# Where the shared expert's first products stand among the router's steps

## The diff under test

The groups are opened in another order: `sgu 0, 1` comes ahead of `table` and `turn`. The products of `sgu 0, 0` are cut in two: four of eight chunks in layer 0, seven of eight in layer 1, stand ahead of TensorE's wait for the mask, the rest behind the ranks. `sgu 0, 1` follows at once, ahead of the table. `sgu 1, 0` is cut in two halves around the list of items. VectorE's product of the first half's gate and up (`activate_shared(0)`) moves from behind the turns to a place ahead of its wait for the table.

```diff
         g.add("act", l, "sgu", 0, 0)
+        g.add("dve", l, "sgu", 0, 1)
         g.add("dve", l, "table")
         g.add("dve", l, "turn")
-        g.add("dve", l, "sgu", 0, 1)
...
-                def shared_in(f, a):
+                def shared_in(f, a, k0, k1):
-                    dst = group(l, "sgu", f, a)
+                    dst = bank(l, "sgu", f, a)
                     pe.wait_ge(shared_loaded, 32 * (l + 1))
                     w = gu[1 if l else 3]
-                    chain(dst[:, 0:n_tok], [(w[:, a, k, P * f:P * f + P], hT[:, k, 0:n_tok]) for k in range(KC)]).then_inc(psum_full, 1)
+                    for k in range(k0, k1):
+                        ins = nc.tensor.matmul(dst[:, 0:n_tok], w[:, a, k, P * f:P * f + P], hT[:, k, 0:n_tok], start=k == 0, stop=k == KC - 1)
+                    if k1 == KC:
+                        ins.then_inc(psum_full, 1)
...
                 dst = group(l, "rank")
+                group(l, "sgu", 0, 0)
+                ahead_of_rank = KC - 1 if l else KC // 2
+                shared_in(0, 0, 0, ahead_of_rank)
                 pe.wait_ge(mask_ready, l + 1)
...
-                shared_in(0, 0)
+                shared_in(0, 0, ahead_of_rank, KC)
+                group(l, "sgu", 0, 1)
+                shared_in(0, 1, 0, KC)
...
-                shared_in(0, 1)
-
                 dst = group(l, "items")
+                group(l, "sgu", 1, 0)
+                shared_in(1, 0, 0, KC // 2)
                 pe.wait_ge(turn_ready, l + 1)
...
-                shared_in(1, 0)
+                shared_in(1, 0, KC // 2, KC)
...
+                activate_shared(0)
+
                 wait_full(dve, l, "table")
...
-                activate_shared(0)
                 wait_full(dve, l, "items")
```

More of the change, by code:

```diff
@@ L2396, in _, with activate_shared @@
                                     ALU.is_equal, ALU.mult).then_inc(id_ready, 1)
+                def activate_shared(f):
+                    wait_full(dve, l, "sgu", f, 1)
+                    wait_emptied(dve, l, "sgu", f, 0)
+                    V.tensor_tensor(act_s[:, f, 0:n_tok], bank(l, "sgu", f, 1)[:, 0:n_tok], silu_s[:, f, 0:n_tok], ALU.mult)\
+                        .then_inc(emptied["dve"], 1)
+                activate_shared(0)
                 wait_full(dve, l, "table")
```

## What the kernel has to compute

```python
def moe(h, prm):
    ...
    scores = jax.nn.sigmoid((t @ prm["w_router"]).astype(jnp.float32))
    _, idx = lax.top_k(scores + prm["b_router"].astype(jnp.float32), TOP_K)
    sel = jnp.take_along_axis(scores, idx, axis=-1)
    w = sel / jnp.sum(sel, axis=-1, keepdims=True) * ROUTED_SCALE
    ...
    gate = jnp.einsum("td,edf->tef", t, prm["w_gate_e"])
    up = jnp.einsum("td,edf->tef", t, prm["w_up_e"])
    act = jax.nn.silu(gate) * up * comb[..., None].astype(t.dtype)
    routed = jnp.einsum("tef,efd->td", act, prm["w_down_e"])
    shared = (jax.nn.silu(t @ prm["w_gate_s"]) * (t @ prm["w_up_s"])) @ prm["w_down_s"]
    return (routed + shared).reshape(B, N, D)
```

## Where the time went without the edit

| what | us |
|---|---|
| median of 3 runs (1570.68 to 1574.01) | 1572.46 |
| the profiled execution's own time | 1573.15 |
| its span | 1571.4 |
| PE busy | 1465.3 (93%) |
| DVE busy | 947.4 (60%) |
| ACT busy | 617.2 (39%) |
| POOL busy | 323.5 (21%) |

### Profiler output for the unedited kernel

The page is one execution under the profiler, slowest core; times in us unless marked ns, Lnnn a source line. Parts: engine busy times, 40 slices in busy tenths (PEclk is TensorE's granted clock), DMA queues, the critical chain, the costliest instruction groups (busy, mean ns, idle before and its releaser), DMA issues.

```text
span 1571.4 us, 22779 instructions
## 1 busy us (share of the span) xinstructions
PE 1465.3 (93%) x7739; PEld 1045.2 (67%) x7739; DVE 947.4 (60%) x1624; ACT 617.2 (39%) x1049; POOL 323.5 (21%) x392
## 2 busy tenths in 40 slices
PE   5999998899989899999999995999899889999996
PEld 2688575688867756777776754876799775555553
DVE  1777879779986466777777757446656641222222
ACT  2422235333334435565655624433455521111211
POOL 4000000001112002555666536000001021211110
PEclk9999999999999989999999997999999999999998
DMA  9943340265586145999999964516255459999993
GB/s 334 332 153 111 134 161 1 92 218 201 194 300 231 77 196 180 344 365 368 367 367 375 372 225 164 199 33 239 81 187 216 149 208 373 372 414 414 414 416 157
DMA packets 116888, 382.36 MB, mean 243 GB/s; under 512 B 13554, under 2 KB 18114, under 8 KB 98128
## 3 DMA queue, kind: packets, MB, share of 16 engines
q1 hardware_dynamic: 100976, 352.08, 59.3%
q0 software_dynamic: 14480, 26.11, 4.9%
q10 hardware_dynamic: 1360, 3.23, 0.5%
HBM read 382.05 MB, written 21.06 MB: 257 GB/s over the span
## 4 chain that ended last, share of the span: by engine, by line
PE 77%; DVE 10%; DMA 8%; ACT 2%; issue 2%; SPq 1%; ACTq 0%; DVEq 0%; POOL 0%; POOLq 0%
PE ps L1416 8%; PE ps L1836 7%; PE ps L1806 6%; DMA ring<-in_w_up_e 4%; PE ps L1643 4%; PE ps L1645 4%; PE ps L1644 4%; PE ps L1782 4%; PE ps L1781 4%; PE ps L1780 4%; PE ps L1839 3%; PE ps L1769 3%; PE ps L1539 2%; PE ps L1540 2%; PE ps L1541 2%; PE ps L1653 2%
## 5 line engine op out<-in xcount | busy, mean ns | idle before, releaser
L2455 DVE TENSOR_TENSOR ring_lo<-ring,m_lo 128x1024 fp32r<-128x1024 f32 x128 | 156.2, 1223 | 11.8 <-ACT m_lo L1285 2.4
L1285 ACT ACTIVATE m_lo<-ring 128x1024 fp32r<-128x1024 f32 x128 | 135.7, 1063 | 40.6 <-PE ps L1782 30.2
L1643 PE MATMUL ps<-ring_lo,w_hi 128*128 128x512 f32 (+1 forms) x384 | 131.5, 342 | 4.7 <-DVE ring_lo L2245 4.5
L2034 DVE SCALAR_TENSOR_TENSOR Grow<-ring,small,Grow 128x512 f32<-128x512 f32 x182 | 131.1, 749 | 3.8
L1644 PE MATMUL ps<-h_lo,w_hi 128*128 128x512 f32 (+1 forms) x384 | 130.3, 339 | 0.0
L1806 PE MATMUL ps<-ring,oT_b 128*64 128x256 f32 x1088 | 124.9, 382 | 2.0 <-DMA ring<-in_w_up_e 1.7
L2480 DVE COPY head<-ps 128x128 f32<-128x128 f32 (+1 forms) x67 | 23.8, 356 | 164.2 <-PE ps L1818 162.3
L917 POOL TENSOR_TENSOR qkv<-qkv,head 128x512 f32<-128x512 f32 (+1 forms) x32 | 37.0, 1157 | 385.6 <-DVE head L2291 385.6
L1806 PEld LDWEIGHTS ps<-ring,oT_b 128*64 128x64 f32 x1088 | 75.3, 137 | 43.0 <-issue 6.8
L1780 PE MATMUL ps<-m_lo,oT_lo 128*128 128x512 f32 x256 | 102.5, 401 | 0.0
L1782 PE MATMUL ps<-m_lo,h_lo 128*128 128x512 f32 x256 | 100.0, 391 | 0.0
(11 more groups left out here) (363 smaller groups left out, 3334.2 us busy)
## 6 DMA issues: line engine op xcount, KB each, us to landing
ring<-in_w_gate_e SPq DMA_DIRECT2D x67, 1024.0 KB, 8.0
ring<-in_w_up_e SPq DMA_DIRECT2D x66, 1024.0 KB, 7.0
ring<-in_w_ada SPq DMA_DIRECT2D x36, 1024.0 KB, 5.4
qkv<-in_w_down_e SPq DMA_DIRECT2D x34, 1024.0 KB, 9.6
ring<-in_w_in SPq DMA_DIRECT2D x13, 2048.0 KB, 11.3
cT<-in_w_down_e SPq DMA_DIRECT2D x16, 1024.0 KB, 9.8
fT<-in_w_down_e SPq DMA_DIRECT2D x16, 1024.0 KB, 13.2
qkv<-in_w_in SPq DMA_DIRECT2D x7, 2048.0 KB, 10.3
```

Source lines behind the costliest of these rows:

```text
L1285: nc.scalar.activation(pair(e_hi, j), pair(gu[u], j), ACT.Copy).then_inc(e_hi_ready, 1)
L1643: nc.tensor.matmul(dst[:, 0:n_tok], hi, h_hi_of[l][:, k, 0:n_tok], start=k == 0, stop=False)
L2034: ins = V.scalar_tensor_tensor(into, w[:, k, :], by, into, ALU.mult, ALU.add)
L2455: V.tensor_tensor(pair(gu_lo[u], j), pair(gu[u], j), pair(e_hi, j).bitcast(f32), ALU.subtract).then_inc(e_lo_ready, 1)
```

## Forecast, written ahead of the run

The prediction took TensorE to bound what follows in the router stage, through layer 0's expert loop. About 8 us from layer 0 and 3 us from layer 1 gave 1572.5 - 8 - 3 = 1561.5 us, range 1558 to 1566.5 us.

## Timing with the edit

The edit hardly moved the run time (-0.47%).

The changed kernel took 1564.84 us (median of 7 runs, 1560.35 to 1567.75) beside 1572.46 us for the kernel before (median of 7 runs on the same occasion, 1568.03 to 1574.01). The ratio is 0.9953, 95% interval 0.9936 to 0.9971: faster by 0.3 to 0.6%. On a second occasion it was 1564.3 against 1571.99 us, ratio 0.9955 (0.9938 to 0.9971).

The account below looks back on a forecast made before the run.

Parts of the forecast that it names:

- the gap ahead of the ranks gives 3.3 us in layer 0: Layer 0, router: half a group, 3.5 us at full clock, just fills TensorE's idle time ahead of the ranks; 3.3 us gained.
- the ranks give 2.5 us by the full clock: Layer 0, ranks: their 5.7 us at half clock should need little more than half; about 2.5 us gained.
- the clock then stays at 2.4 GHz, and the first group gives 2.3 us: Layer 0, behind the filled gap: full clock holds, so the first group no longer takes 9.38 us against 7.11; 2.3 us gained.
- gathers start some 5 us earlier and do not hold the loop: Layer 0, ahead of the expert loop: token list waits for half a group, not a whole one; gathers some 5 us earlier.
- 3 us from layer 1, little of it ahead of the table: Layer 1: VectorE paces the table; behind it the 3.70 us second group no longer precedes the list's matmuls; 3 us counted.
- The rival, that the clock falls in spite of the filled gap: Layer 0: half group, ranks and second group at 1.2 GHz, table some 8 us later, about 1577 us; chance of slower 0.02.

## Looking back

### Why the prediction was near in time and off in its terms

**The main cause.** Between the mask and the token table the router goes back and forth between TensorE and VectorE, and VectorE needs some 13 us for the weights of the picks, the ranks' positions and the identifiers (in the kernel after, from the mask at 565.5 us to the last identifier at 578.9 us). In layer 0 TensorE paces all that follows up to the expert loop, so every microsecond in which it stands still or runs at 1.2 GHz there is lost. Before the change it lost about 8.3 us of that kind in layer 0: 3.4 us idle ahead of the ranks, 2.6 us in the ranks (5.7 us at clock 0.50, 3.1 at 1.00), 2.3 us in the first group, the first product over eight chunks for the shared expert (9.38 us against 7.11). After it lost about 2.8: 1.7 in a dip of the clock behind the ranks, 1.1 in a wait for gathered rows. The stretch from the addition of the router's bias to the first expert product became 44.6 - 39.4 = 5.2 us shorter there, and 1.2 us shorter in layer 1. The whole program became 7.6 us shorter by the medians, 1572.46 to 1564.84 us; the 1.2 us that the stretches do not hold were not located.

**It takes both parts of the change.** With the chunks ahead of the ranks alone the kernel took 1576.6 us, with the new order alone 1574.8 us, each not faster than the 1572 us before; together 1564.3 us beside them. Half a group taken ahead of the ranks is missing behind them, where it covered VectorE's identifiers: TensorE idles again, goes through the table at VectorE's pace (4.09 against 2.30 us) and runs partly at half the clock behind it (8.79 us for a group instead of 7.11). The second group ahead of the table fills that place. With the chunks alone and useless products put into that place, layer 1's stretch became 2.1 us shorter although TensorE had 6 us more to do (the kernel took 1573.8 us, which is not clear of the 1576.6 us by the noise). The new order alone leaves the first hole as it was, and only makes the table later.

**Predicted: the gap ahead of the ranks gives 3.3 us in layer 0.** Right. Where the half group was computed there and thrown away, and computed again later, layer 0's stretch grew by 3.4 us: the moved work is worth its own length.

**Predicted: the ranks give 2.5 us by the full clock.** Right in size: 5.7 us became 3.1.

**Predicted: the clock then stays at 2.4 GHz, and the first group gives 2.3 us.** This step failed in most profiles. In the first profile of the change the clock fell to 0.53 for 3.6 us behind the ranks with TensorE busy all the time, and 24 matmuls took 12.26 us; in a second profile of the same kernel they took 10.5 us at clock 1.00. So the term is 0.6 us or 2.3, by execution. The prediction took it that with the idle time filled the clock would stay up, and gave the term its full size.

**Predicted: gathers start some 5 us earlier and do not hold the loop.** The start was about right: counted from the router's bias, the first gather began 3.4 us earlier in the first profile (the list of items 3.1 us) and 5.1 us in the second (the list 4.8 us). That gathers do not hold the loop failed. TensorE's work ahead of the first transposes of gathered rows had become shorter still, and in both profiles it waited 1.1 us for the gather. The road from the list to the rows is almost 8 us long: GpSimd can begin at 587.3 us, and the rows are there at 595.0.

**Predicted: 3 us from layer 1, little of it ahead of the table.** This term was too large in its stretch, which became 1.2 us shorter, and the gain was not where it was placed. By the prediction's own working half of another group takes the place of the 3.70 us group ahead of the list, which leaves half of 3.70 us, not 3. And it left out the cover: seven of eight chunks ahead of the ranks leave nine behind them. TensorE then waited 0.9 us for the identifiers, spent 2.04 us on a table that took 1.19 us in the kernel before, and did the next half group at clock 0.54. This is the table of the kernel before:

```profile
1272.59 1.19 PE L1734 MATMUL ps<-m_lo,oT_lo 128*128 128x128 f32 x8
```

Counted from the bias (1262.63 us before, 1257.75 after), the table began 8.8 us behind it instead of 10.0, and the items came at 14.5 instead of 15.0: the 1.2 us were won ahead of the table, half of it was lost again up to the list, and as much was won behind the list. Where the seven chunks were thrown away and all sixteen stood behind the ranks, the clock stayed at 1.00 and the stretch was 0.7 us shorter than in the changed kernel, with 3 us more work. By the medians layer 1 may be worth more than its stretch: with the change in layer 0 alone the kernel took 1567.8 us, 2.9 us more than with the whole change, but the intervals overlap.

**The sum.** 1561.5 us was forecast, with a range of 1558 to 1566.5 us, which holds the 1564.84 us measured. Of the 11 us of gain, 6.4 came in the stretches and 7.6 by the medians. What the stretches miss is in the clock behind the ranks (1.7 us), the gather (1.1) and layer 1 (1.8). That the time came out nearer to the forecast than the terms do is luck as far as these runs show: no term accounts for the 1.2 us between 6.4 and 7.6. The rival, that the clock falls in spite of the filled gap, came true in part, and cost 1.7 us and not the 15 that were set for it, because the fall lasted only 3.6 us and spared the ranks.

**What stays open.** Runs of the changed kernel spread over 1559 to 1568 us. Its two profiles differ by 7.7 us of span: 1.8 us in the two stretches, nearly all of it the dip behind the ranks, 3.2 us between the stretches, 1.7 us behind the second and 1.1 us ahead of the first. Why the kernel with the chunks alone was 4.6 us slower, while its stretches were only 0.9 us longer, stays open too; its profile has the rest where the edit changes nothing.

### What to carry to other kernels

When two engines take turns in a chain, work put into one of the waits is taken out of another. Count the cover of every wait before and after: a filler moved forward must be replaced where it stood, or the hole only moves. Where the other engine set the pace of short matmuls here, TensorE paid twice, once in the wait (4.35 us in layer 1 with the chunks alone) and once at half clock in the work behind it (5.78 us for a group instead of 3.70); 6 us of useless products in that place then made the stretch 2.1 us shorter, and 7 us of them cost 1.7 us in layer 0. That is also a cheap test for such a hole. Once the compute is packed, look for the next road in the chain that nobody had to wait for, here the list's way through GpSimd and a gather.

### What the hardware showed that was not expected

TensorE's granted clock fell without idle time. In five of six profiles of kernels with the four chunks ahead in layer 0, the shared group behind the ranks ran partly at half clock (24 matmuls in 12.26 us, twice; 8 in 5.40 us, twice; 32 in 15.70 us), with TensorE busy since before the four chunks; in the sixth, with the same work ahead, 24 took 10.5 us. What it did just before the fall was 20 matmuls of 32 columns and 32 of one column. That those small products bring the fall was not tried. The Trainium skill, "TensorE: Matmul & The Clock Gate", section "Why this matters for your kernels", advises against long idle gaps between bursts of matmuls because such a gap brings the clock back to half. The trace agrees for the gaps: with the chunks alone, in layer 1, TensorE stood idle for 4.35 us, and the clock was 0.51 in the last 3.2 us of them and 0.50 through the table behind it. The dip of 0.53 with a busy TensorE shows that to fill the gap was not enough.

The first gather's DMA took 5.20 us from the start of its instruction to the rows: 1.87 us of the instruction itself and 3.3 us behind it. All DMA queues together moved 60 GB/s in that time, so the gather moved at most 0.31 MB and not the 0.52 MB of 128 x 1024 floats. The window, from the start of the instruction to the transposes:

```profile
589.82:595.06 5.24, 4.15 (x10) 1.52 (x8) 3.19 (x3) 1.85 (x3) 4.58 (x6) 1.00 0.24 60
```

The Trainium skill, "DMA: Bandwidth & Descriptors", section "Anatomy of one DMA — SWDGE (gpsimd) path", gives a fixed 2.0 us and the bytes at 436 GB/s; for 0.31 MB that makes an estimate of at most 2.7 us by that page. The trace has more, 3.3 us even if one counts from the end of the instruction.
